# First group's feed-forward: two convolution taps read from the PSUM bank by VectorE, the first tap and two columns written by ScalarE

**Profiler page.** How to read it: one execution, slowest core, us unless ns; L and a number is a source line. 1 busy time by engine, 2 the same in 40 slices (tenths; PEclk the granted TensorE clock), 3 DMA queues, 4 the chain that set the end, 5 groups by cost and what they waited for, 6 DMA issues and landing times.

```text
span 2631.1 us, 40619 instructions
## 1 busy us (share of the span) xinstructions
PE 2473.1 (94%) x15758; PEld 2180.2 (83%) x15758; DVE 1475.7 (56%) x2335; ACT 1207.3 (46%) x1956; POOL 1445.6 (55%) x2062
## 2 busy tenths in 40 slices
PE   8999999999998998999999987888799998999997
PEld 7999887888897798989889864666577787999997
DVE  2333576332476587653568458988854555453345
ACT  3211355443453534454444465676686735333233
POOL 3322677565576954444478786433244455555564
PEclk9999999999999999999999998999899998999998
DMA  3111222233223222222234322454112222222222
GB/s 140 41 42 49 89 87 88 89 102 94 92 77 108 87 81 67 79 67 79 67 95 144 107 89 68 128 185 147 46 59 99 81 86 86 83 85 91 89 87 83
DMA packets 100651, 234.45 MB, mean 89 GB/s; under 512 B 15530, under 2 KB 36554, under 8 KB 100074
## 3 DMA queue, kind: packets, MB, share of 16 engines
q1 hardware_dynamic: 88928, 209.90, 25.5%
q10 hardware_dynamic: 11530, 21.94, 2.3%
HBM read 218.35 MB, written 13.45 MB: 88 GB/s over the span
## 4 chain that ended last, share of the span: by engine, by line
PE 31%; DVE 14%; ACT 3%; issue 2%; POOL 1%; ACTq 0%; DMA 0%; DVEq 0%; POOLq 0%
PE PS L701 9%; PE PS L702 9%; PE PS L705 9%; DVE SC L2247 2%; DVE m8a L2249 2%; DVE cvA L1912 1%; PE PS L980 1%; DVE cvA L1910 1%; PE PS L965 1%; POOL SC L1672 1%; PE PS L874 1%; PE PS L951 1%; POOL WL L1613 1%; DVE XL L2009 1%; DVE ssc L2219 0%
## 5 line engine op out<-in xcount | busy, mean ns | idle before, releaser
L1613 POOL TENSOR_TENSOR WL<-RAW,WH 128x256 fp32r<-128x256 f32 x1432 | 1134.6, 822 | 1124.4 <-ACT WH L1120 1123.8
L701 PE MATMUL PS<-XH,WH 128*128 128x272 f32 (+3 forms) x3288 | 1046.9, 329 | 31.7 <-DVE XL L2009 9.9
L702 PE MATMUL PS<-XL,WH 128*128 128x272 f32 (+3 forms) x3288 | 1030.7, 324 | 0.0
L705 PE MATMUL PS<-XH,WL 128*128 128x272 f32 (+3 forms) x3288 | 861.5, 324 | 0.1
L701 PEld LDWEIGHTS PS<-XH,WH 128*128 128x128 f32 x3288 | 623.4, 190 | 101.8 <-issue 53.3
L1120 ACT ACTIVATE WH<-RAW 128x1024 fp32r<-128x1024 f32 (+2 forms) x398 | 386.2, 970 | 603.8 <-DMA RAW<-in_slabs 578.9
L702 PEld LDWEIGHTS PS<-XL,WH 128*128 128x128 f32 x3288 | 623.3, 190 | 38.4 <-issue 1.0
L705 PEld LDWEIGHTS PS<-XH,WL 128*128 128x128 f32 x3288 | 553.9, 189 | 40.6 <-POOL WL L1613 0.5
L701 PE MATMUL PS<-HH,WH 128*128 128x272 f32 (+1 forms) x880 | 264.0, 315 | 20.4 <-DVE HL L2030 16.8
L702 PE MATMUL PS<-HL,WH 128*128 128x272 f32 (+1 forms) x880 | 261.4, 312 | 0.0
L705 PE MATMUL PS<-HH,WL 128*128 128x272 f32 (+1 forms) x880 | 216.6, 311 | 0.0
(11 more groups left out here) (338 smaller groups left out, 3126.9 us busy)
## 6 DMA issues: line engine op xcount, KB each, us to landing
RAW<-in_slabs SPq DMA_DIRECT2D x268, 512.0 KB, 3.5
RAW<-in_slabs SPq DMA_DIRECT2D x96, 384.0 KB, 3.1
RAW<-in_slabs SPq DMA_DIRECT2D x36, 256.0 KB, 2.7
KP<-in_ck SPq DMA_DIRECT2D x16, 256.0 KB, 3.4
VP<-in_ck SPq DMA_DIRECT2D x16, 256.0 KB, 3.5
KP<-in_cv SPq DMA_DIRECT2D x16, 256.0 KB, 3.0
VP<-in_cv SPq DMA_DIRECT2D x16, 256.0 KB, 3.4
xb_rows<-spill ACTq DMA_DIRECT2D x8, 272.0 KB, 4.4
```

Source lines behind the costliest of these rows:

```text
L701: pe.matmul(o, WH[n % 3][:, k, :], hi(k)[:, c], start=first, stop=False)
L702: pe.matmul(o, WH[n % 3][:, k, :], lo(k)[:, c], start=False, stop=False)
L705: mm = pe.matmul(o, WL[n % 3][:, k, :], hi(k)[:, c], start=False, stop=last)
L1613: pool.tensor_tensor(WL[n % 3][:, rows, :], RAW[n % 3][:, rows, :], WH[n % 3][:, rows, :].bitcast(F32), ALU.subtract).then_inc(w_lo, 1)
```

**Timings so far.**

- median of 3 runs: 2638.22 us (2633.76 to 2641.49)
- profiled execution: 2632.81 us, span 2631.1 us
- busy, TensorE: 2473.1 us, 94%
- busy, VectorE: 1475.7 us, 56%
- busy, ScalarE: 1207.3 us, 46%
- busy, GpSimd: 1445.6 us, 55%

**Reference program.**

```python
def causal_dwconv(ext, w):
    t = ext.shape[1] - (CONV_W - 1)
    out = ext[:, CONV_W - 1:] * w[CONV_W - 1]
    for j in range(CONV_W - 1):
        out = out + ext[:, j:j + t] * w[j]
    return out
...
def conv_ffn(x, hist, w_up, conv_w, conv_b, w_down):
    hu = x @ w_up
    ext = jnp.concatenate([hist, hu], axis=1)
    hc = causal_dwconv(ext, conv_w) + conv_b
    y = (jax.nn.silu(hc[..., :D_FF]) * hc[..., D_FF:]) @ w_down
    return y, ext[:, -(CONV_W - 1):]
```

**Change tried.** In passes 0 and 2 the copy of the whole bank into a row of SBUF is gone, and with it the row's two cleared columns. ScalarE writes the first tap and the bias (scale and shift of the bank) as before, and copies the bank's last two columns into the row that the second group starts from, which GpSimd did. VectorE takes the two other taps straight from the bank, each over the columns that have the position they need (from column 2 and from column 1 on), and counts the bank as emptied after the second. What waited for the count of finished convolutions in these passes now waits for the count of emptied banks.

The rows `extA0` and `extA1` of pass 2 are no longer allotted, and the semaphore `edge_zero` is gone. The rest of the diff:

```diff
--- before.py
+++ after.py
...
@@ -1230,7 +1229,7 @@
 
                 layer, gr = pz // 2, pz % 2
                 ext, cv = ffn_place(pz)[0:2]
-                fpar = (fpar0, fpar1)[layer]
+                fpar, carry = ((fpar0, carry0), (fpar1, carry1))[layer]
                 if pz == 0:
                     act.wait_ge(mm_done, F0A)
                     act.wait_ge(ln_d, KD)
@@ -1239,7 +1238,6 @@
                 if pz == 2:
                     act.wait_ge(roped, 28)
                     act.wait_ge(pst_out, 16)
-                    act.wait_ge(edge_zero, 4)
                 if gr == GA:
                     act.wait_ge(fpar_in, 48 if layer else 32)
                 for n, nb, c0 in blocks:
@@ -1254,7 +1252,7 @@
                         c = c0 + q
                         for j in range(2):
                             s = n + 2 * q + j
-                            u = 2 * FC * pz + 2 * c + j
+                            u, v = 2 * FC * pz + 2 * c + j, 2 * FC * layer + 2 * c + j
                             beside(s, 0)
                             ahead(s)
                             if s >= F1A + DOTS67:
@@ -1262,19 +1260,25 @@
                                     rectified(t)
                                     rectified(t + 1)
                             act.wait_ge(mm_done, s + 1)
-                            act.wait_ge(conv_done, u + 1)
-                            act.wait_ge(st_done, u + 1)
-                            for dst, src_ in zip(group_parts(ext[j], gr, HIST), slot_parts(s)):
-                                ins = act.activation(dst, src_, ACT.Copy)
                             if gr == GA:
                                 act.wait_ge(hmul, FC * pz + c)
-                                ins = act.activation(cv[j][:, 0:HALF], slot(s), ACT.Identity,
-                                                     scale=fpar[:, 2 * c + j, 2:3], bias=fpar[:, 2 * c + j, 3:4])
-                            ins.then_inc(evac_done[s % 2], 1)
+                                act.activation(cv[j][:, 0:HALF], slot(s), ACT.Identity,
+                                               scale=fpar[:, 2 * c + j, 2:3], bias=fpar[:, 2 * c + j, 3:4])
+                                act.activation(carry[:, 2 * c + j, :], slot(s)[:, HALF - HIST:HALF],
+                                               ACT.Copy).then_inc(st_done, 1)
+                            else:
+                                act.wait_ge(conv_done, v + 1)
+                                act.wait_ge(st_done, u + 1)
+                                for dst, src_ in zip(group_parts(ext[j], gr, HIST), slot_parts(s)):
+                                    ins = act.activation(dst, src_, ACT.Copy)
+                                ins.then_inc(evac_done[s % 2], 1)
                             if j == 0 and q:
                                 hidden_high(pz, q - 1, c - 1)
                             if j == 1:
-                                act.wait_ge(conv_done, u + 2)
+                                if gr == GA:
+                                    wait_emptied(act, s - 1)
+                                else:
+                                    act.wait_ge(conv_done, v + 2)
                                 w = EXTG[gr] - HIST
                                 if pz == 2 and c >= GATE_TANH:
                                     act.wait_ge(h_lo, FC * pz + c)
@@ -1705,15 +1709,7 @@
                 layer, gr = pz // 2, pz % 2
                 ext = ffn_place(pz)[0]
                 carry = (carry0, carry1)[layer]
-                if gr == GA:
-                    if pz == 0:
-                        pool.wait_ge(mm_done, F0A)
-                    else:
-                        pool.wait_ge(roped, 28)
-                        pool.wait_ge(pst_out, 16)
-                    for j in range(2):
-                        pool.memset(ext[j][:, 0:HIST], 0.0).then_inc(edge_zero, 1)
-                else:
+                if gr == GB:
                     pool.wait_ge(fpar_in, 32 if pz == 1 else 64)
                     pool.wait_ge(st_done, 2 * FC * pz + 2)
                     if pz == 3:
@@ -1728,14 +1724,11 @@
                         if gr == GB:
                             if s == F0C:
                                 pool.wait_ge(cmm, 4)
-                            pool.wait_ge(conv_done, u + 1)
+                            pool.wait_ge(conv_done, 2 * FC * layer + local + 1)
                             pool.tensor_copy(ext[j][:, 0:HIST], carry[:, local, :])
                             pool.tensor_copy(sample_cols(ext[j], HIST, HIST + DEC, HIST + DEC)[:, :, 0:HIST],
                                              fhist[:, local, :, :]).then_inc(ext_hist, 1)
-                        wait_emptied(pool, s)
-                        if gr == GA:
-                            pool.tensor_copy(carry[:, local, :], ext[j][:, HALF:HALF + HIST]).then_inc(st_done, 1)
-                        else:
+                            wait_emptied(pool, s)
                             pool.tensor_copy(fst[:, local, 0:2], ext[j][:, HALF:HALF + HIST])
                             pool.tensor_copy(fst[:, local, 2:18].rearrange("p (s q) -> p s q", s=SEQS),
                                              sample_cols(ext[j], HIST, HIST + DEC, 2)).then_inc(st_done, 1)
@@ -1911,6 +1904,14 @@
                 dve.wait_ge(tap_sem, value)
                 dve.scalar_tensor_tensor(out, row[:, 1:1 + w], taps_w[1], out, ALU.mult, ALU.add).then_inc(done, 1)
 
+            def bank_taps(bank, out, taps_w, value, s):
+
+                dve.scalar_tensor_tensor(out[:, 2:HALF], bank[:, 0:HALF - 2], taps_w[0], out[:, 2:HALF], ALU.mult,
+                                         ALU.add).then_inc(tap, 1)
+                dve.wait_ge(tap, value)
+                dve.scalar_tensor_tensor(out[:, 1:HALF], bank[:, 0:HALF - 1], taps_w[1], out[:, 1:HALF], ALU.mult,
+                                         ALU.add).then_inc(evac_done[s % 2], 1)
+
             for jj in range(4):
                 n = 8 + 3 * jj
                 dve.wait_ge(mm_done, n + 2)
@@ -2029,11 +2030,19 @@
                     dve.wait_ge(sc_acc, 48)
                 dve.tensor_tensor(hl(q), hf[:, 0:WID[pz % 2]], hh(q).bitcast(F32), ALU.subtract).then_inc(h_lo, 1)
 
-            def hidden(pz, c):
+            def convolved(pz, c, s):
+
+                if pz % 2 == GA:
+                    wait_emptied(dve, s - 1)
+                    wait_emptied(dve, s)
+                else:
+                    dve.wait_ge(conv_done, 2 * FC * (pz // 2) + 2 * c + 4)
+
+            def hidden(pz, c, s):
 
                 cv, hf = ffn_place(pz)[1:3]
                 if pz == 2 and c >= GATE_TANH:
-                    dve.wait_ge(conv_done, 2 * FC * pz + 2 * c + 4)
+                    convolved(pz, c, s)
                     dve.scalar_tensor_tensor(cv[1][:, 0:HALF], cv[0][:, 0:HALF], 0.5, cv[1][:, 0:HALF], ALU.mult,
                                              ALU.mult).then_inc(gated, 1)
                     dve.wait_ge(gated, c - GATE_TANH + 1)
@@ -2055,8 +2064,6 @@
                 ext, cv = ffn_place(pz)[0:2]
                 fpar = (fpar0, fpar1)[layer]
                 dve.wait_ge(fpar_in, 48 if layer else 32)
-                if gr == GA:
-                    dve.wait_ge(edge_zero, 2 + 2 * layer)
                 w = EXTG[gr] - HIST
                 for n, nb, c0 in blocks:
                     for q in range(nb):
@@ -2065,20 +2072,24 @@
                             s, local = n + 2 * q + j, 2 * c + j
                             u = 2 * FC * pz + local
                             beside(s, 0)
-                            wait_emptied(dve, s)
-                            if gr == GB:
+                            if gr == GA:
+                                dve.wait_ge(st_done, u + 3)
+                            else:
+                                wait_emptied(dve, s)
                                 dve.wait_ge(ext_hist, 2 * FC * layer + local + 1)
                             if j == 0 and FC * pz + c:
                                 dve.wait_ge(hmul, FC * pz + c)
                             taps_w = [fpar[:, local, t:t + 1] for t in range(4)]
                             if gr == GB:
                                 first_tap(ext[j], cv[j][:, 0:w], w, taps_w, tap, 6 * FC * layer + 2 * FC + 2 * local + 1)
-                            other_taps(ext[j], cv[j][:, 0:w], w, taps_w, tap,
-                                       6 * FC * layer + (local + 1 if gr == GA else 2 * FC + 2 * local + 2), conv_done)
+                                other_taps(ext[j], cv[j][:, 0:w], w, taps_w, tap, 6 * FC * layer + 2 * FC + 2 * local + 2,
+                                           conv_done)
+                            else:
+                                bank_taps(slot(s), cv[j], taps_w, 6 * FC * layer + local + 1, s)
                             if j == 0 and q:
                                 hidden_rest(pz, q - 1, c - 1)
```

(9 more changed lines are left out.)

**Effect.** Faster: a run takes 0.52% less time than it did.

The changed kernel takes 2619.46 us (median of 4 runs, 2616.70 to 2628.06), beside 2638.19 us for the kernel before: a ratio of 0.9948, with a 95% interval of 0.9927 to 0.9969. Timed again beside the experiments it took 2620.19 us against 2637.26 us, a ratio of 0.9931 (0.9915 to 0.9947). The profiled execution shown here is the slowest of the first four, 2628.06 us with a span of 2626.3 us.

A forecast was written before the change was run, and what follows sets the result against it. TensorE was taken to bound the first pass, VectorE's chain the selection stretch of the second. Taps 5 us and block ends 3 to 4, less 1 to 2 for the held bank, gave 7 us: 2631 us, 8 in 10 between 2619 and 2645.

The forecast's parts named there:

- No gain in the pass that TensorE bounds: First pass, 300 to 760 us: TensorE the only limit, so VectorE and ScalarE savings worth nothing except at block ends.
- The block ends: Where the first projection slab awaits the last hidden rows: 0.4 + 0.5 us off at perhaps four of eight, 3 to 4 us.
- The earlier start: ScalarE swaps a 582 ns copy per slab for one of about 0.2 us, so taps start some 0.4 us sooner.
- The taps on the chain in the selection stretch: Second pass, 1770 to 1940 us: the two taps' 18 us on VectorE's chain shrink by 28%, saving 5 us.
- the operation of 687 ns: Same-size operation with one PSUM operand, taken as the bank taps' price: the pair goes from 1.91 to 1.37 us.
- The bank held longer: Bank held until VectorE's second tap; in the VectorE-bound stretch TensorE runs less far ahead, losing 1 to 2 us.
- The strongest way to a slower kernel: Selection rounds (63 us) delay the bank's release; if a quarter becomes TensorE waiting, 16 us lost, 5 won, about 2650 us.
- faster by over 0.3%: Whole kernel: outcome given 0.43, beside 0.42 for within 0.3% and 0.15 for slower.

**Why the prediction was right, and what its sum missed.**

**The main cause** is that VectorE's two taps no longer read two SBUF operands while GpSimd works in SBUF. At the first eight up slabs of pass 2, where GpSimd adds scores in operations of 1.8 to 2.8 us, the second tap fell from 2098 to 750 ns, and the stretch to the ninth slab from 121.8 to 112.2 us. With ScalarE's whole copy put back, so that what differed from the kernel before was the taps' operand, with the bank's release behind it, and GpSimd's small copy, 10.4 of 17.1 us remained. With the taps back in the SBUF row and only GpSimd's waits and copies gone, 3.6 us remained. Between these two kernels, which both keep the copy and leave GpSimd free, the operand and the release are worth 6.9 us by themselves; the other 3.6 of the 10.4 us come already from GpSimd's changed order, which removes a part of the same collision (both taps, the product of hidden rows and their rest took 41.8 us in the first stretch before, and 34.8 with that order). With GpSimd made to wait again beside taps in the bank, all of the gain remained (2619.11 us). The second cause, not much smaller, is the copy of 582 ns that ScalarE no longer makes: putting it back cost 6.6 us.

The Trainium skill, page "SBUF — State Buffer", section "SBUF: two separate sides", says that GpSimd and a VectorE operation with two SBUF inputs take turns at a shared port pair, each for its whole instruction, if GpSimd reads SBUF too. The trace agrees: the tap that began 0.17 us before GpSimd's addition took 0.76 us, the one that began under it 2.76 us, and none of the 176 taps from the bank took more than 0.752 us.

**No gain in the pass that TensorE bounds: right.** Pass 0 was said to be worth nothing but its block ends. From its ninth to its 44th up slab it took 261.3 us before and after, though the pair of taps was stretched there too: 1.91 us on the mean of the pass before, 1.50 after.

**The block ends, put at 3 to 4 us: the right place, and too little.** The prediction took 0.9 us off at each of perhaps four of the eight block ends, where TensorE waits for the last hidden rows: 0.4 for taps that start sooner and 0.5 for shorter ones. Before, TensorE waited at four of them, once in pass 0 (HL) and three times in pass 2 (HLA; total us, times, longest):

```profile
PE PS L701 <- DVE HL L2030: 2.9, 1, 2.9
PE PS L701 <- DVE HLA L2030: 14.8, 3, 7.1
```

and after:

```profile
PE PS L700 <- DVE HL L2031: 0.4, 1, 0.4
PE PS L700 <- DVE HLA L2031: 4.4, 2, 2.4
```

These waits fell from 17.7 to 4.8 us. Shortly before the three that are left, matmuls of the same down slabs wait 4.2 us in all with no releaser in the profile; if these count too, 8.7 us came off, still more than twice the 3 to 4. In pass 0 it is little: in a run of the changed taps where TensorE's clock was full throughout, the pass took 334.6 us from first to last tap, beside 335.6 before, 1 us. The most came off at the end of the first block of pass 2, 7.1 to 2.4 us with 0.5 of those before it: there the last second tap and the product behind it took 2.78 and 2.65 us before, and 0.75 and 0.85 after. The earlier start was sized rightly: a copy of 582 ns gave way to one of 163, guessed at 0.2 us.

**The taps on the chain in the selection stretch, put at 5 us: the right place, the wrong account.** The taps' share of the chain from 1770 to 1940 us did halve, 18 to 9 us, but the stretch from the 21st to the 33rd slab lost only 3.3 us; with ScalarE's copy put back it lost 0.7 us. Most of the gain there came with the copy's end, after which the taps start sooner behind ScalarE, and less from taps that are shorter: three traces without the copy take 165.6 to 165.9 us here, three with it 168.2 to 169.1. The price of a bank tap was off as well: the operation of 687 ns that the prediction took for it has a constant as its factor, and a tap measured 750. The taps became only 3 us shorter there (twelve pairs of 1.77 us, then of 1.50). So the halved share of the chain isn't time saved: the chain ran over other work instead, TensorE's matmuls with 18% of it.

**The bank held longer, put at a loss of 1 to 2 us: at most that.** TensorE's wait for a bank in pass 2, before:

```profile
PE PS L701 <- ACT cvA L1271: 8.3, 2, 5.5
```

and after:

```profile
PE PS L700 <- DVE cvA L1912: 8.6, 4, 4.0
```

VectorE now ends it, and not ScalarE, and over the pass it is 0.3 us longer; in the changed kernel timed again it is 9.8 us, 1.5 longer. In the selection stretch, where the loss was expected, it is shorter: 6.3 us from 1770 to 1940 us, in place of 8.3. The strongest way to a slower kernel, selection rounds between a full bank and its release, stayed off.

**What the sum missed: it priced the taps by their means from 1586 us on, and looked for them on the chain only from 1770 to 1940 us.** That window leaves out the first four slabs of pass 2, and its mean of 1089 ns for the second tap hides the other four of the first block, at 2358 ns; behind them the second tap took 812, 958 and 1048 ns in the next three stretches. The prediction expected shorter taps because the bank would be the faster operand; but a tap takes 750 ns from the bank and as much from an undisturbed row, and the GpSimd work that stretched it stood in no term of the sum. So the block ends were sized too small, and the first stretch was put at nothing. That stretch measured 9.5 us, more than the whole forecast of 7. The taps became 10.8 us shorter there (eight pairs of 755 + 2098 ns, then of 1.50 us), but that the two numbers lie close is chance. With the taps back in the row and GpSimd free, the pair took 3.43 us and the stretch was 6.1 us shorter all the same. What TensorE waited for in this stretch, before:

```profile
PE PS L701 <- DVE Z L1954: 9.8, 5, 4.2
PE PS L701 <- DVE HLA L2030: 7.1, 1, 7.1
PE PS L843 <- DVE ra L2205: 4.0, 1, 4.0
```

and after:

```profile
PE PS L700 <- DVE Z L1955: 12.2, 5, 4.4
PE PS L700 <- DVE HLA L2031: 2.4, 1, 2.4
```

The wait for the last hidden rows lost 4.2 us (with the 0.5 us counted against it), and a wait of 4.0 us for a VectorE step of the attention (line 2205), which stood behind a stretched tap and a stretched rest, is gone; the wait for sums (Z) grew by 2.4. TensorE's own busy time fell by 3.8 us, from 97.6 to 93.8, as its clock rose from 0.86 to 0.91.

So the direction and the place of two terms held, and the case that was given 43 chances in 100, faster by over 0.3%, came. That the time fell into the range was luck: 2619.46 us lies 0.5 us above its lower end of 2619, and the gain of 18.7 us is more than twice the 7 of the sum. The time by stretch, as measured in the traces: 9.5 us to the ninth slab of pass 2, 1.4 to the 21st, 3.3 to the 33rd, nothing behind, and 1 us in pass 0: 15 us, which the scatter of single runs (8 us between the ends of six runs of one kernel) allows beside the 17 to 19 of the medians.

**What to carry to other kernels.**

Before VectorE reads a row in SBUF that was copied out of PSUM for it, ask whether it can read the bank itself: a copy goes, and where GpSimd works beside it, the operation keeps its own length. Look at a group's longest case and where in time it stands, not at its mean; a mean well above the shortest (here 1089 ns beside 750) says that something else is in the way. Moving the other engine's work in time moved such a collision here, for the most part, to other operations with two SBUF rows. And what a shorter operation is worth stands in the waits of the engine that bounds the kernel, here TensorE's at the block ends, and not in the sum of its durations.

**What was not expected of the hardware.**

A tap (a multiplication by a column of scalars, one a partition, and an addition) took 748 to 750 ns on the mean from the bank, and about 750 ns in the row where nothing disturbed it (755 ns for the first tap at the first eight slabs): the bank isn't faster in itself. The row that the prediction took for it, the same operation with a constant as the factor, takes 687 ns.

TensorE's clock fell early in pass 0 in the profiled run of the changed kernel. Windows of it (busy us of each engine, granted clock):

```profile
365.00:375.00 10.00, 10.00 (x48) 8.39 (x48) 3.07 (x8) 2.71 (x5) 2.71 (x5) 0.50 0.16 52
375.00:385.00 10.00, 10.00 (x40) 8.01 (x39) 2.19 (x3) 3.57 (x5) 3.70 (x5) 0.89 0.18 54
```

From 365 to 375 us the clock is at 0.50, its lower level of 1.2 GHz. By its mean of 0.62 from 363 to 365 us it fell at about 363.5 us, within a wait of 3.07 us for the norm's rows that ended at 364.09 us and that stands, at 2.9 to 3.1 us, in every trace here (3.08 us before). Of six traces, three show a fall of some 14 us there, one a short one, and two none: the kernel before, and the changed one with GpSimd made to wait, with a clock of 1.00 from 365 to 379 us. With the long fall the first block of pass 0 took 78.1 to 78.4 us, and without it 73.2 and 74.3 us. That is about 4 to 5 us against the changed kernel in two of its traces, and one reason why the profiled spans differ by less than the medians. Whether the change brings the fall on is open: the changed kernel with GpSimd made to wait, which showed none, isn't faster over its runs (2619.11 us beside 2620.19). In the first stretch of pass 2 the mean clock rose from 0.86 to 0.91 as TensorE waited less, and its busy time fell by 3.8 us; that part of the 9.5 us goes with the clock and wasn't separated from what shortened the waits.
